# Fetching two expert units with one transfer, into two neighbouring places of the weight ring

## The chip, the cores and the metric

The kernel runs on one core of a Trainium2 chip. The metric is the device time of one execution in microseconds: 1444.06 us as the median of three runs (1443.55 to 1444.11). TensorE (PE in the profile) multiplies, PEld is its weight load, VectorE is DVE, ScalarE is ACT, GpSimd is POOL, and SyncE (SP) does nothing here but issue the weight transfers, in one fixed order. A transfer is spread over 16 DMA engines, each of which serves 8 of the 128 partitions.

## The reference

Two model blocks run one after the other on 256 tokens of width 1024, all in float32. The first block has two layers, each a mixer (windowed attention, then a gated linear recurrence) followed by a mixture of experts; the second block has an "even" and an "odd" mixer. The change touches the mixture of experts alone, which every layer of the first block ends with:

```python
def expert_choice_moe(x, w_router, w_gate_up, w_down):        # 16 experts, each takes 32 tokens
    aff = softmax(x @ w_router)
    gates, idx = top_k(swapaxes(aff, 1, 2), 32)
    xs = x[idx]                                                # (16, 32, 1024)
    g, u = split(einsum('becd,edf->becf', xs, w_gate_up), 2)   # w_gate_up: 16 x 1024 x 2048
    out = einsum('becf,efd->becd', silu(g) * u, w_down) * gates  # w_down: 16 x 1024 x 1024
    return zeros_like(x).at[idx].add(out)
...
x = layer_norm(ALPHA * x + ffn, ln_ffn_g[layer], ln_ffn_b[layer])
```

Each expert brings 8 MB of gate and up weights and 4 MB of down weights, which are used for 32 tokens and never again: 16 experts in two layers make 384 MB.

## The kernel before, in words

**Units and places.** All large weights travel as units of 4096 floats a partition, 16 KB x 128 partitions = 2 MB. They land in a ring of eight places (`B.slot[0]` to `[7]`) with a ninth, the spare, further up in memory. An expert has six units: `gu{layer}_{e}_0` to `_3` hold two rows a partition of its gate and up weights each, `down{layer}_{e}_0` and `_1` half of its down weights each. `units()` (L270) writes the whole program's list of (unit, place, unit that was there before). In layer 0 the experts use places 0 to 7 in turn from a certain unit on, in layer 1 all nine.

**SP.** `loads()` (L540) walks through that list. For each unit SP waits until the unit that was in the place is free (`("free", before)`, told by the last matmul that reads it) and then issues one transfer (L566), which raises the semaphore `slot{n}_filled`. The down weights of expert 15 are cut in four pieces of 512 KB each (4 KB a partition), with a semaphore for each piece (L555). What SP issues behind the experts is, in layer 0, the weights of the recurrent mixer (`lru2`, `lru3`, `rgate`, ...), and in layer 1 those of the even mixer (`even_narrow`, `even_qk`, `even_v`, `even_gg`).

**TensorE.** `experts_tensor()` does the experts in order. For each of the four `gu` units it waits for `("arrived", name)`, multiplies (L1408, 16 matmul rows of the profile) and frees the unit. Then come silu on ScalarE (L1762), the product with the other half on VectorE (L1646), two transposes on TensorE (L1420), the copy of their result (L1771), and the down units (L1438, 32 rows of the profile each). After every fourth expert the outputs are added into the tokens (L1455).

**Expert 15.** Here the token sums are put straight into PSUM: ahead of its third and ahead of its fourth `gu` unit TensorE multiplies x by the identity (L1401, 4 rows), which in the program's order stands between the units. The down product is `last_outs_tensor()` (L1461):

```python
self.idle_products_tensor(K[5], 2)      # L415, keeps TensorE at work
pieces(0, range(PACK))                  # four pieces of down 0, L1474, each waits for its own arrival
pieces(1, (0,))                         # first piece of down 1
back(0)                                 # L1483, needs the copied result of down 0
pieces(1, range(1, PACK))               # the other three pieces of down 1
self.idle_products_tensor(K[5], 2)
back(1)
```

After `back(1)` the layer norm closes the layer (L1686 to L1716), and the next mixer starts from its result.

Of the kernel before, what the change touches and what calls it, by code (L numbers as in the profile page):

```python
# [14 lines left out]
P = 128  # L15
D = 1024
S = 256
H = S // P
T = D // P
DEPTH = 2  # L20
# [3 lines left out]
UNIT = 4096  # L24
SLOTS = 8
SPARE = SLOTS
# [11 lines left out]
NE = 16  # L38
# [91 lines left out]
def laid_out(w):  # L130

    rows = lambda a, c0, c: a.reshape(P, T, -1)[:, :, c0:c0 + c].reshape(P, T * c)
    out = {"u_ada": np.stack([np.stack([rows(w["ada_w_2"][layer], c * 512, 512) for c in range(NA)]) for layer in range(DEPTH)])}
    down = w["moe_w_down"].reshape(DEPTH, NE, 2, 2, P, 2, D)
    out["u_down"] = down[:, 0:NE - 1].transpose(0, 1, 2, 4, 3, 5, 6).reshape(DEPTH, NE - 1, 2, P, UNIT)
# [133 lines left out]

def units():  # L270
# [32 lines left out]
    for layer in range(DEPTH):  # L303
        experts = expert_units(layer)
        occupant[SPARE] = "lru1" if layer else None
        ring = []
        for c, i in FIRST_UNITS[layer]:
            slot = SPARE if i == SPARE else turn[i]
            if c is None:
                put(next(experts), slot)  # L310
                ring.append(slot)
            else:
                put(f"ada{layer}{c}", slot)
        state["slots"], state["at"] = ring if layer else [slot for slot in ring if slot != SPARE], 0
        for name in experts:
            put(name)
        if layer == 0:
            first = [state["slots"][(state["at"] + i) % SLOTS] for i in range(SLOTS)]
            for name, i in (("lru2", 0), ("lru2_hi", 1), ("lru3", 2), ("lru3_hi", 3), ("rgate", 4), ("igate", 5), ("lru0", 6),
                            ("lru0_hi", 0), ("decay_room", 1), ("lru1", 2), ("lru1_hi", 3), ("lru_out0", 7), ("lru_out1", 4)):  # L320
                put(name, first[i])
            turn = first
# [22 lines left out]
class Program:  # L345
# [195 lines left out]
    def loads(self):  # L541
# [5 lines left out]
        for name, slot, before in B.units:  # L547
            if name.endswith("_hi") or name == "decay_room":
                continue
            if before is not None:  # L550
                sp.wait_ge(*sig.after("free", before))
            if name.startswith("down") and name.split("_")[1] == str(NE - 1):
# [29 lines left out]

    def unit_parts(self, name, slot):
# [6 lines left out]
        if name.startswith("down"):  # L590
# [3 lines left out]
            return [(slot, d["u_down"][layer][e][k])]  # L594
# [2537 lines left out]
def buffers(nc, ctx):  # L3132
# [16 lines left out]
    B.slot, B.slot_r = (list(s) for s in zip(*[M.take_both(f"weight_ring{i}", UNIT) for i in range(SLOTS)]))  # L3149
# [172 lines left out]
```

## Time and profile before

| | us |
|---|---|
| median of 3 runs | 1444.06 |
| the profiled execution, its own time | 1444.1 |
| span of its trace | 1442.7 |
| TensorE busy | 1115.7 (77%) |
| VectorE busy | 468.5 (32%) |
| ScalarE busy | 319.8 (22%) |
| SP's DMA queue, share of 16 engines | 81.6% |

The page of the profile cuts the span into 40 slices of 36 us. The line PE gives TensorE's busy share in tenths, the line DMA that of the 16 DMA engines, and the line GB/s what they moved. The expert stages are the two long stretches with 427 to 428 GB/s, roughly 290 to 580 us for layer 0 and 740 to 1158 us for layer 1. A row of the timeline gives start, duration, engine, line, operation, what it writes and reads, and in square brackets how long the engine had been idle and what ended that.

### The profile page before, as it was taken

To read this page: it belongs to the slowest core of one execution; us is meant where nothing else is said; L and a number is where in the kernel's file an instruction comes from. 1 tells how busy PE (TensorE), PEld (TensorE's weight loads), DVE (VectorE), ACT (ScalarE), POOL (GpSimd) and SP (SyncE) were. 2 spreads that over 40 slices of the span, in tenths; PEclk is the share of its full clock that TensorE was granted. 3 is DMA by queue.
4 is the path that set the end of the run, shared out by engine and by line. 5 is a ranking of instruction groups with operands and counts; after the bars stand their busy time and mean duration, and the time that the engine had idled before them with its cause. 6 is when DMAs were issued, how large, how long until landed. Compare 5 with 4: busy or idle time off the path is not lost.

```text
span 1442.7 us, 19524 instructions
## 1 busy us (share of the span) xinstructions
PE 1115.7 (77%) x8573; PEld 628.4 (44%) x8573; DVE 468.5 (32%) x948; ACT 319.8 (22%) x610; POOL 87.9 (6%) x116
## 2 busy tenths in 40 slices
PE   8999766588485566999985656656665799989998
PEld 7656312263132111897641211112111289644897
DVE  5536202201110100777720100100100078564874
ACT  4512110000310000374210000000000056443540
POOL 2311100000000000050120000000000010000100
PEclk9999968899688868999997878888877899999999
DMA  9948999999999999848999999999999963214720
GB/s 377 394 175 336 419 430 427 427 428 426 428 427 427 428 428 422 369 172 350 411 376 428 428 427 427 428 427 427 428 427 427 422 272 145 88 45 161 276 108 30
DMA packets 42700, 501.29 MB, mean 347 GB/s; under 512 B 6398, under 2 KB 7892, under 8 KB 13432
## 3 DMA queue, kind: packets, MB, share of 16 engines
q1 hardware_dynamic: 37440, 492.78, 81.6%
q10 hardware_dynamic: 3112, 5.96, 1.2%
q8 instruction: 68, 1.11, 0.3%
q0 software_dynamic: 2064, 1.30, 0.3%
q14 instruction: 16, 0.13, 0.0%
HBM read 498.92 MB, written 1.10 MB: 347 GB/s over the span
## 4 chain that ended last, share of the span: by engine, by line
DMA 44%; PE 38%; DVE 8%; ACT 5%; SPq 2%; issue 1%; POOL 1%; DVEq 0%; ACTq 0%; POOLq 0%
DMA weight_ring<-in_moe_w_gate_up 29%; DMA weight_ring<-in_u_down 11%; PE bank L1408 6%; PE bank L369 5%; PE bank L632 3%; PE bank L1438 3%; PE bank L370 3%; PE bank L371 3%; PE bank L372 3%; DMA weight_ring<-in_u_ctx_kv 2%; SPq L555 2%; DMA weight_ring<-in_u_last 2%; PE bank L1060 1%; PE bank L1856 1%; DVE weight_ring_rounded L410 1%
## 5 line engine op out<-in xcount | busy, mean ns | idle before, releaser
L1408 PE MATMUL bank<-weight_ring,expert_tokens 128*32 128x512 f32 x1952 | 295.2, 739 | 172.9 <-DMA weight_ring<-in_moe_w_gate_up 167.9
L1408 PEld LDWEIGHTS bank<-weight_ring,expert_tokens 128*32 128x32 f32 x1952 | 62.7, 123 | 380.0 <-DMA weight_ring<-in_moe_w_gate_up 214.8
L1438 PE MATMUL bank<-weight_ring,actT 128*32 128x256 f32 x1760 | 138.0, 471 | 54.8 <-DMA weight_ring<-in_u_down 45.9
L1646 DVE TENSOR_TENSOR act<-silu,bank 128x256 f32<-128x256 f32 x32 | 13.4, 420 | 407.8 <-ACT silu L1762 407.8
L1438 PEld LDWEIGHTS bank<-weight_ring,actT 128*32 128x32 f32 x1760 | 64.2, 131 | 121.2 <-DMA weight_ring<-in_u_down 53.0
L1762 ACT ACTIVATE silu<-bank 128x256 f32<-128x256 f32 x32 | 12.3, 384 | 454.9 <-PE bank L1408 454.9
L1660 DVE COPY expert_outs<-bank 32x256 f32<-32x256 f32 x60 | 25.1, 418 | 226.1 <-PE bank L1438 225.1
L410 DVE TENSOR_TENSOR weight_ring_rounded<-weight_ring,weight_ring_rounded 128x1024 fp32r<-128x1024 f32 (+1 forms) x76 | 89.2, 1234 | 14.0 <-ACT weight_ring_rounded L394 13.8
L394 ACT CAST weight_ring_rounded<-weight_ring 128x1024 fp32r<-128x1024 f32 (+1 forms) x72 | 69.9, 1044 | 19.0 <-DMA weight_ring<-in_u_qkv 8.9
L1779 ACT COPY expert_outs<-bank 32x256 f32<-32x256 f32 x60 | 21.8, 364 | 204.4 <-PE bank L1438 203.7
L524 POOL TENSOR_TENSOR norm_rstd<-norm_var,minus_half 128x1 f32<-128x1 f32 x12 | 12.1, 1008 | 844.1 <-DVE norm_var L1695 646.8
L1420 PE MATMUL bank<-ident,act 128*128 128x128 f32 x64 | 17.5, 361 | 40.2 <-DVE act L1646 40.2
L415 PE MATMUL bank<-ident 128*128 128x128 f32 x340 | 44.3, 284 | 4.6 <-DMA ident<-in_k_ident 3.7
L415 PEld LDWEIGHTS bank<-ident 128*128 128x128 f32 x340 | 40.9, 196 | 7.8 <-DMA ident<-in_k_ident 3.7
L1420 PEld LDWEIGHTS bank<-ident,act 128*128 128x128 f32 x64 | 10.1, 206 | 74.1 <-DVE act L1646 74.1
L369 PE MATMUL bank<-weight_ring,even_yT 128*128 128x512 f32 x64 | 29.3, 598 | 0.4 <-DVE even_yT L2551 0.4
L370 PE MATMUL bank<-even_h_hi_rounded,weight_ring_rounded 128*128 128x256 f32 x96 | 27.9, 290 | 1.6 <-DVE weight_ring_rounded L410 1.6
L369 PE MATMUL bank<-weight_ring,attention_out 128*128 128x512 f32 x64 | 28.1, 594 | 0.0
L369 PE MATMUL bank<-weight_ring,r 128*128 128x512 f32 x64 | 27.7, 593 | 0.2 <-DVE r L1961 0.2
L1856 PE MATMUL bank<-convolved,weight_ring 128*128 128x256 f32 x128 | 27.8, 379 | 0.0
L370 PE MATMUL bank<-odd_h_hi_rounded,weight_ring_rounded 128*128 128x256 f32 x96 | 27.3, 285 | 0.0
L1455 PE MATMUL bank<-expert_outs,back 128*128 128x512 f32 x48 | 23.4, 618 | 4.9 <-DVE expert_outs L1660 4.0
(527 smaller groups left out, 1859.5 us busy)
## 6 DMA issues: line engine op xcount, KB each, us to landing
weight_ring<-in_moe_w_gate_up SPq DMA_DIRECT2D x122, 2048.0 KB, 36.8
weight_ring<-in_u_down SPq DMA_DIRECT2D x55, 2048.0 KB, 36.5
weight_ring<-in_u_ada SPq DMA_DIRECT2D x9, 2048.0 KB, 7.9
weight_spare<-in_moe_w_gate_up SPq DMA_DIRECT2D x6, 2048.0 KB, 39.9
weight_spare<-in_u_down SPq DMA_DIRECT2D x5, 2048.0 KB, 40.7
weight_ring<-in_u_last SPq DMA_DIRECT2D x16, 512.0 KB, 33.3
weight_ring<-in_u_lru SPq DMA_DIRECT2D x4, 2048.0 KB, 22.0
weight_spare<-in_u_ada SPq DMA_DIRECT2D x3, 2048.0 KB, 12.4
```

The source lines that it names most:

```text
L369: return self.pe.matmul(out, sh, mh, start=start, stop=stop)
L370: self.pe.matmul(out, sl, mh, start=start, stop=False)
L371: self.pe.matmul(out, sh, ml, start=False, stop=False)
L372: return self.pe.matmul(out, sh, mh, start=False, stop=stop)
L394: a.copy(hi[:, c], raw[:, c]).then_inc(*sig.tell("weights_rounded", ("rounded", name, i)))
L410: v.tensor_tensor(lo[:, c], raw[:, c], hi[:, c], ALU.subtract).then_inc(*sig.tell("weights_split", ("weights", name, i)))
L415: self.pe.matmul(bank[:, 0:P], self.B.ident, self.B.ident, start=True, stop=True)
L555: sp.dma_start(dst[:, i], src[:, i]).then_inc(*sig.tell(f"last{name[-1]}{i}_loaded", ("arrived", name, i), by=16))
L632: last = pe.matmul(out, *operands, start=(parts == self.HIGH and t == 0 and first), stop=(parts == self.WEIGHTS_REST and t == T - 1), skip ...
L1408: last = pe.matmul(up[CAP * j:CAP * (j + 1), :], B.xs[:, t, e * CAP:(e + 1) * CAP], w[:, t % 2, :, j, :], start=(t == 0), stop=(t == T - 1))
L1438: last = pe.matmul(K[3][CAP * q:CAP * (q + 1), 0:QC], B.actT[i][:, s, j * CAP:(j + 1) * CAP], w[:, jj, s, q, :], start=(j == 0 and s == 0) ...
L1856: last = pe.matmul(self.lru_bank(job)[:, ff * S:(ff + 1) * S], w[:, z * LB + n, at:at + P], B.xc[:, 2 * n + c], start=(c == 0), stop=(c == 1))
```

## The change

From expert 8 of layer 0 and expert 5 of layer 1 on, the units of an expert are fetched two at a time: `gu_0` with `gu_1`, `gu_2` with `gu_3`, `down_0` with `down_1`. Only the down weights of expert 15 keep their pieces. One transfer brings 32 KB a partition, into places 2n and 2n+1, which are now two halves of one buffer (`B.slot_pair`); SP waits until both places are free, and both units have arrived when the one transfer has. To keep that possible, `units()` deals out the places in pairs from there on (the first pair of neighbours among the four places that are next), and takes the spare out of the ring of layer 1. The down weights lie in memory so that both halves of a partition's row follow each other. There are 23 such transfers in layer 0 and 32 in layer 1, 55 in all for 110 units.

```diff
-    out["u_down"] = down[:, 0:NE - 1].transpose(0, 1, 2, 4, 3, 5, 6).reshape(DEPTH, NE - 1, 2, P, UNIT)
+    out["u_down"] = down[:, 0:NE - 1].transpose(0, 1, 4, 2, 3, 5, 6).reshape(DEPTH, NE - 1, P, 2 * UNIT)
...
+PAIRS_FROM = (8, 5)
+def in_pair(name):
+    if name[0:2] not in ("gu", "do"):
+        return False
+    layer, e, k = (int(i) for i in name.lstrip("guodwn").split("_"))
+    return e >= PAIRS_FROM[layer] and k % 2 == 0 and not (name.startswith("down") and e == NE - 1)
...
-        for name in experts:
-            put(name)
+        queue, names = ring if layer else [slot for slot in ring if slot != SPARE], list(experts)
+        while names:
+            near = queue[0:4]
+            pairs = [slot for slot in near if slot % 2 == 0 and slot != SPARE and slot + 1 in near]
+            if in_pair(names[0]) and SPARE in queue:
+                queue.remove(SPARE)
+                continue
+            taken = [pairs[0], pairs[0] + 1] if in_pair(names[0]) and pairs else queue[0:1]
+            for slot in taken:
+                put(names.pop(0), slot)
+                queue.remove(slot)
+                queue.append(slot)
...
+            if i and in_pair(B.units[i - 1][0]) and slot % 2 and slot == B.units[i - 1][1] + 1:
+                continue
             if before is not None:
                 sp.wait_ge(*sig.after("free", before))
+            if in_pair(name) and slot % 2 == 0 and slot < SPARE and B.units[i + 1][1] == slot + 1:
+                other, _, other_before = B.units[i + 1]
+                if other_before is not None:
+                    sp.wait_ge(*sig.after("free", other_before))
+                src = self.pair_source(name)
+                sp.dma_start(B.slot_pair[slot // 2], src).then_inc(*sig.tell(f"slot{slot}_filled", ("arrived", name), ("arrived", other), by=16))
+                continue
...
+    def pair_source(self, name):
+        layer, e, k = (int(i) for i in name.lstrip("guodwn").split("_"))
+        if name.startswith("gu"):
+            return self.d["moe_w_gate_up"][layer][e].rearrange("(p t) n -> p (t n)", t=T)[:, 2 * k * D * 2:2 * k * D * 2 + 2 * UNIT]
+        return self.d["u_down"][layer][e]
...
+    B.slot_pair, rounded = (list(s) for s in zip(*[M.take_both(f"weight_ring{i}", 2 * UNIT) for i in range(SLOTS // 2)]))
+    B.slot, B.slot_r = ([both[i // 2][:, i % 2 * UNIT:(i % 2 + 1) * UNIT] for i in range(SLOTS)] for both in (B.slot_pair, rounded))
```

The first place is TensorE at the end of layer 0's experts, from the down product of expert 14 to that of expert 15. In the kernel before, 83 and 85 in the names are places 4 and 5, and 75 is place 0:

```order
L1401 MATMUL bank<-x_tokens,ident 128x512 x2
L1408 MATMUL bank<-weight_ring_83,expert_tokens 32x512 [waits slot4_filled]
L1408 MATMUL bank<-weight_ring_83,expert_tokens 32x512 x7
L1401 MATMUL bank<-x_tokens,ident 128x512 x2
L1408 MATMUL bank<-weight_ring_85,expert_tokens 32x512 [waits slot5_filled]
L1408 MATMUL bank<-weight_ring_85,expert_tokens 32x512 x7
L1420 MATMUL bank<-ident,act_139 128x128 [waits acts]
```

In the changed kernel 79 is the buffer of places 4 and 5 together, and the lines have moved by 36:

```order
L1437 MATMUL bank<-x_tokens,ident 128x512 x2
L1444 MATMUL bank<-weight_ring_79,expert_tokens 32x512 [waits slot4_filled]
L1444 MATMUL bank<-weight_ring_79,expert_tokens 32x512 x7
L1437 MATMUL bank<-x_tokens,ident 128x512 x2
L1444 MATMUL bank<-weight_ring_79,expert_tokens 32x512 x8
L1456 MATMUL bank<-ident,act_131 128x128 [waits acts]
```

TensorE's order is the same; the fourth unit's wait is gone, since its arrival is now that of the third, and the product of x with the identity still stands between the two.

The second place is SP at the end of layer 1's experts. In the kernel before, 85 and 75 are places 5 and 0, 89 is 7, 81 is 3, 77 is 1, 83 is 4 and 79 is 2:

```order
L566 DMA weight_ring_85<-in_moe_w_gate_up 128x4096 [waits experts_up]
L566 DMA weight_ring_75<-in_moe_w_gate_up 128x4096 [waits experts_down]
L566 DMA weight_ring_89<-in_moe_w_gate_up 128x4096 [waits experts_down]
L566 DMA weight_ring_81<-in_moe_w_gate_up 128x4096 [waits experts_up]
L555 DMA weight_ring_77<-in_u_last 128x1024 [waits experts_up]
L555 DMA weight_ring_83<-in_u_last 128x1024 [waits experts_up]
...
L566 DMA weight_ring_75<-in_u_even_narrow 128x3584 [waits experts_up]
L566 DMA weight_ring_77<-in_u_even_qk 128x4096 [waits experts_down]
L566 DMA weight_ring_79<-in_u_even_v 128x4096
L566 DMA weight_ring_89<-in_u_even_gg 128x4096 [waits experts_up]
```

In the changed kernel 81 is the buffer of places 6 and 7, 77 that of 2 and 3, 75 that of 0 and 1:

```order
L579 DMA weight_ring_81<-in_moe_w_gate_up 128x8192 [waits experts_down]
L579 DMA weight_ring_77<-in_moe_w_gate_up 128x8192 [waits experts_up]
L584 DMA weight_ring_75<-in_u_last 128x1024 [waits experts_up]
L584 DMA weight_ring_75<-in_u_last 128x1024 x3
...
L595 DMA weight_ring_75<-in_u_even_narrow 128x3584 [waits experts_down]
L595 DMA weight_ring_75<-in_u_even_qk 128x4096 [waits experts_down]
L595 DMA weight_ring_77<-in_u_even_v 128x4096 [waits experts_up]
L595 DMA weight_ring_81<-in_u_even_gg 128x4096
```

The last four gate and up units of layer 1 are two transfers. `even_narrow` went into the place of a gate and up unit of expert 15 and now goes into that of `down1_15_0`, so SP waits for the last down product's first half ahead of it; `even_qk` went into the place of `down1_15_0` and now goes into that of `down1_15_1`. In layer 0 every unit keeps its place.

## Rows read from the trace of the kernel before

**Rows 1.** The page: slices of 36 us, SP's queue, the chain's shares.
```profile
DMA  9948999999999999848999999999999963214720
GB/s 377 394 175 336 419 430 427 427 428 426 428 427 427 428 428 422 369 172 350 411 376 428 428 427 427 428 427 427 428 427 427 422 272 145 88 45 161 276 108 30
q1 hardware_dynamic: 37440, 492.78, 81.6%
DMA 44%; PE 38%; DVE 8%; ACT 5%; SPq 2%; issue 1%; POOL 1%; DVEq 0%; ACTq 0%; POOLq 0%
```
**Rows 2.** Busy time by windows, in layer 1; columns in the first line.
```profile
core 0: us, PE busy (x) PEld busy (x) DVE busy (x) ACT busy (x) POOL busy (x), PEclk, DMA share, GB/s
1000.00:1100.00 100.00, 62.32 (x476) 19.34 (x467) 7.78 (x16) 5.93 (x16) 0.00 (x0) 0.78 1.01 428
```
**Rows 3.** Timeline of TensorE, layer 1: two gate and up units, two experts apart.
```profile
1013.72 3.48 PE L1408 MATMUL bank<-weight_ring,expert_tokens 128*32 128x512 f32 x16 [3.05 <-DMA weight_ring<-in_moe_w_gate_up]
...
1072.43 3.64 PE L1408 MATMUL bank<-weight_ring,expert_tokens 128*32 128x512 f32 x16 [1.88 <-DMA weight_ring<-in_moe_w_gate_up]
```
**Rows 4.** Timeline, end of layer 0's experts.
```profile
571.31 1.98 PE L1401 MATMUL bank<-x_tokens,ident 128*128 128x512 f32 x4
...
574.39 1.92 PE L1408 MATMUL bank<-weight_ring,expert_tokens 128*32 128x512 f32 x16 [1.10 <-DMA weight_ring<-in_moe_w_gate_up]
...
578.88 2.55 PE L1474 MATMUL bank<-weight_ring,actT 128*32 128x128 f32 x80
...
581.58 1.96 PE L1483 MATMUL bank<-expert_outs,back 128*128 128x512 f32 x4
...
583.48 1.73 PE L1474 MATMUL bank<-weight_ring,actT 128*32 128x128 f32 x48
...
584.56 0.38 PEld L1474 LDWEIGHTS bank<-weight_ring,actT 128*32 128x32 f32 x16 [0.27 <-DMA weight_ring<-in_u_last]
...
585.14 0.71 PE L415 MATMUL bank<-ident 128*128 128x128 f32 x4
```
**Rows 5.** Chain that ended last, same stretch: start, us, what.
```profile
574.39 1.97 PE bank L1408 x16
578.95 1.93 PE bank L1474 x64
...
588.30 1.32 DVE x_tokens L1709 x2
```
**Rows 6.** Timeline, end of layer 1's experts and start of the even mixer.
```profile
1145.89 1.93 PE L1408 MATMUL bank<-weight_ring,expert_tokens 128*32 128x512 f32 x16 [0.58 <-DMA weight_ring<-in_moe_w_gate_up]
...
1152.39 0.33 SPq L566 DMA_DIRECT2D weight_ring<-in_u_even_qk  x1
...
1156.28 0.65 PE L1474 MATMUL bank<-weight_ring,actT 128*32 128x128 f32 x16 [0.62 <-DMA weight_ring<-in_u_last]
...
1157.56 0.65 PE L1474 MATMUL bank<-weight_ring,actT 128*32 128x128 f32 x16 [0.63 <-DMA weight_ring<-in_u_last]
...
1158.13 0.71 PE L415 MATMUL bank<-ident 128*128 128x128 f32 x4
...
1161.83 1.78 ACT L394 CAST weight_ring_rounded<-weight_ring 128x896 fp32r<-128x896 f32 x2 [3.03 <-DMA weight_ring<-in_u_even_narrow]
...
1164.88 1.06 ACT L2094 ACTIVATE flat<-x_tokens 128x1024 f32<-128x1024 f32 x1 [1.27 <-DVE x_tokens L1716]
```
**Rows 7.** DMA issues: count, KB each, median us from issue to landing.
```profile
weight_ring<-in_moe_w_gate_up SPq DMA_DIRECT2D x122, 2048.0 KB, 36.8
...
weight_ring<-in_u_even_out SPq DMA_DIRECT2D x2, 2048.0 KB, 7.7
```
**Rows 8.** Timeline of TensorE: expert products after idle times of about 2 us.
```profile
398.96 5.37 PE L1408 MATMUL bank<-weight_ring,expert_tokens 128*32 128x512 f32 x32
...
528.90 3.54 PE L1408 MATMUL bank<-weight_ring,expert_tokens 128*32 128x512 f32 x16 [2.36 <-DMA weight_ring<-in_moe_w_gate_up]
...
955.00 3.24 PE L1408 MATMUL bank<-weight_ring,expert_tokens 128*32 128x512 f32 x16 [2.01 <-DMA weight_ring<-in_moe_w_gate_up]
...
1052.78 1.92 PE L1408 MATMUL bank<-weight_ring,expert_tokens 128*32 128x512 f32 x16 [2.09 <-DMA weight_ring<-in_moe_w_gate_up]
```

More of the change, by code:

```diff
@@ L313, in units @@
                 put(f"ada{layer}{c}", slot)
-        state["slots"], state["at"] = ring if layer else [slot for slot in ring if slot != SPARE], 0
-        for name in experts:
-            put(name)
+        queue, names = ring if layer else [slot for slot in ring if slot != SPARE], list(experts)
[10 more added lines that the diff above has]
+                queue.append(slot)
         if layer == 0:
-            first = [state["slots"][(state["at"] + i) % SLOTS] for i in range(SLOTS)]
+            first = queue
             for name, i in (("lru2", 0), ("lru2_hi", 1), ("lru3", 2), ("lru3_hi", 3), ("rgate", 4), ("igate", 5), ("lru0", 6),
@@ L546, in loads @@
             sp.dma_start(B.x[:, half, :], x_rows[:, half, :]).then_inc(*sig.tell(f"x{half}_loaded", ("x", "input", half), by=16))
-        for name, slot, before in B.units:
+        for i, (name, slot, before) in enumerate(B.units):
             if name.endswith("_hi") or name == "decay_room":
+                continue
+            if i and in_pair(B.units[i - 1][0]) and slot % 2 and slot == B.units[i - 1][1] + 1:
                 continue
@@ L593, in unit_parts @@
                 return [(slot.rearrange("p (j n) -> p j n", j=PACK), d["u_last"][layer][k].rearrange("j p n -> p j n"))]
-            return [(slot, d["u_down"][layer][e][k])]
+            return [(slot, d["u_down"][layer][e][:, k * UNIT:(k + 1) * UNIT])]
         if name.startswith("ada"):
@@ L3148, in buffers @@
     ring = M.at
-    B.slot, B.slot_r = (list(s) for s in zip(*[M.take_both(f"weight_ring{i}", UNIT) for i in range(SLOTS)]))
+    B.slot_pair, rounded = (list(s) for s in zip(*[M.take_both(f"weight_ring{i}", 2 * UNIT) for i in range(SLOTS // 2)]))
+    B.slot, B.slot_r = ([both[i // 2][:, i % 2 * UNIT:(i % 2 + 1) * UNIT] for i in range(SLOTS)] for both in (B.slot_pair, rounded))
     room = M.at
```

## The prediction

> **What bounds the kernel now.** I read the page first. In its slices the DMA engines stand at nine tenths or more in both expert stages, at 427 to 428 GB/s, slice after slice, and the chain that ended last is 44% DMA [rows 1]. The reader is to see that this figure is the same with the clock granted to TensorE high or low, so it is a ceiling of the transfers. The window table says the same of one stage: in 100 us of layer 1 TensorE is busy 62 us at a mean granted clock of 0.78, the DMA share is 1.01 and the rate 428 GB/s [rows 2]. So in there TensorE waits for each unit as it lands. The timeline gives the pace: two gate and up units that lie 12 units apart both begin when their DMA ends, 58.71 us apart, or 4.8925 us for 2 MB [rows 3].
>
> A stage that is bound by transfers is paid for at its two ends as well. At the end of layer 0's experts the last gate and up unit begins at 574.39 when it lands. The eight pieces of the last down product land behind it, the last at 584.56, and TensorE ends 0.6 us after that, at 585.14 [rows 4]. Between these two moments it is nearly the engine that is late: the chain that ended last goes through the unit at 574.39, the down product at 578.95 and on to the norm at 588.30, without a DMA [rows 5]. So the time from the landing of the last gate and up unit to the end of the last down product is full. In layer 1 the same stretch runs from 1145.89 to 1158.13, with its last piece at 1157.56; there the pieces came late and TensorE waited for them [rows 6]. This tail is where I look for what the pairs cost.
>
> **The change part by part.**
>
> *The transfers.* 110 units become 55 transfers of twice the size. Their price comes from two lengths that the trace has. A piece with 4 KB a partition takes 1.271 us: eight of them between 574.39 and 584.56 [rows 4]; the last two of layer 1 are 1.28 us apart [rows 6]. A unit with 16 KB a partition takes 4.8925 us [rows 3]. Both have 128 rows and one signal. So three pieces' worth of bytes cost 4.8925 - 1.271 = 3.62 us, one costs 1.207, and 1.271 - 1.207 = 0.064 us is what a transfer costs beside its bytes (0.076 from the 1.28). The trace has no transfer with 32 KB a partition. On the same line it takes 8 x 1.207 + 0.064 = 9.72 us against 9.785 for two units, which saves 0.064. That makes 23 x 0.064 = 1.5 us in layer 0 and 32 x 0.064 = 2.0 in layer 1: 3.5 us, or 4.2 by 0.076. The ends: nothing is saved, if a row of 32 KB is cut into two of the old ones; and 110 x 0.064 = 7.0 us (8.4 by 0.076) if all that exceeds the bytes goes. A loss I exclude, since the rate rises with the row from 4 to 16 KB and bytes and engines stay. I take 3.5, the line through both rows.
>
> The Trainium skill ("DMA: Bandwidth & Descriptors", section "Where 436 GB/s comes from") gives a ceiling of 435 GB/s on the SBUF side. By it a unit can't take less than 4.82 us and the gain is 8.0 us at most, as an estimate from that page; the two rows put the ceiling at 434.
>
> *The longer waits of SP.* A pair is issued when both places are free, so later than its first unit was. Behind it on SP stand all further transfers, and TensorE waits for those. What hides this is the queue: a unit lands 36.8 us after its issue, seven and a half units behind the front [rows 7]. With pairs, three of four places-of-two are still in flight or queued when one has landed, 29 us of transfers, while TensorE needs for a landed pair two units of at most 3.64 [rows 3] and, for a down pair, about 2 us of silu and transposes before it: some 10 us. The queue doesn't run dry, with 9 places or with the 8 that layer 1 keeps. Price 0. Without that cover it would be several us for every pair.
>
> *The tail of each layer.* This is what no longer overlaps. The third unit of expert 15 was done while the fourth came in. Now both land together, at the moment at which the fourth landed. Behind that landing TensorE does the third unit (1.92), the product of x with the identity (1.98), which stands between the two in its order, and only then the fourth, from whose start to the down product there are 578.88 - 574.39 = 4.49 us [rows 4]. So the down product starts 1.92 + 1.98 + 4.49 = 8.39 us after the landing instead of 4.49. From there, with all pieces landed, the rows give the sum back 2.70 us later, the last three pieces 4.60 later and 48/80 of 2.55 = 1.53 us long: it ends 6.13 us after its start [rows 4]. Layer 0: 574.39 + 8.39 + 6.13 = 588.91 instead of 585.14, 3.8 us later. Layer 1: 1145.89 + 14.52 = 1160.41 instead of 1158.13, 2.3 us later, since there TensorE had waited for pieces [rows 6]. Both lie on the path: the norms and all that follows start there [rows 5]. Sum 6.05 us. What follows moves with it: the recurrent mixer is TensorE's, and layer 1's stream of transfers dips at its start (376 GB/s in that slice) because places come free late [rows 1].
>
> *The clock in the tail.* 9.72 us ahead of the last pair the pair before it lands. 32 rows of expert products after an idle time take 5.37 us, partly at the low clock [rows 8], and the product with the identity 1.98; then TensorE idles 2.4 us. After such idle times the rows go both ways: a unit takes 3.54 us after 2.36 idle, 3.24 after 2.01, but 1.92 after 2.09 [rows 8]. The slow ones are at 1.2 GHz. If the third unit meets that, the tail is 1.6 us longer. The ends are 0 and 3.2 us for the two layers. I take it in one of the two: 1.6.
>
> *The even mixer's weights.* `even_narrow` now waits for the first half of the last down product: 1145.89 + 8.39 + 64/80 of 2.55 = 1156.3. A 2 MB transfer issued to an empty queue lands after 7.7 us [rows 7], so by 1164.0, and the cast of 1.78 us ends by 1165.8. ScalarE's next row needs the normed tokens, which move from 1164.88 to 1167.2 [rows 6]. So it is hidden, with over 1 us to spare: price 0, and 2.2 us if that cover were gone. `even_qk` likewise moves with the end of the last product.
>
> Sum: -3.5 + 6.05 + 1.6 = +4.15 us on the profiled execution's own 1444.1 (its span is 1442.7, 1.4 us lie around it): 1448.2 us. The median is 1444.06, the same time for this purpose.
>
> **The rivals.**
>
> *Rows of 32 KB are cut in two.* Then the transfers don't get cheaper, while waits and tail stay. For it: no row of over 16 KB is in the trace. Against it: nothing there shows a cut either. 1444.1 + 6.05 + 1.6 = 1451.8.
>
> *The whole overhead goes.* If what exceeds the bytes is hidden inside longer rows, the gain is 7.0 to 8.4 and the time 1443.4 to 1444.8. For it: the rate of rows 2 is within 1.5% of the line's ceiling of 434. Against it: the overhead is as large in absolute terms for 16 KB as for 4 KB, by construction of my line only, since two lengths can't test it.
>
> *Faster: each transfer has a fixed time that the queue doesn't hide.* A 2 MB transfer on an empty queue takes 7.7 us instead of 4.89 [rows 7], so 2.8 us are fixed. If a tenth of that showed in every transfer, 55 fewer would save 15.4 us: 1436.4. It decides from 0.19 us a pair on, where it outweighs the tail, the clock and 2.9 us. Against it: the same overhead sits in the pieces, and there all of it comes to 0.064 us. The Trainium skill (same page, section "Anatomy of one DMA — SWDGE (gpsimd) path") has about 2.0 us fixed for each transfer beside bytes over 436 GB/s. By that sum 55 transfers would be worth 110 us, as an estimate from that page; it is told for GpSimd's path and one transfer at a time, and the steady 4.89 us of rows 3 disagree with it for a full queue.
>
> **How the numbers follow.** 0.2% or 2.9 us is what a measurement of this kernel can tell from no change. My forecast with its three clocks has 0.64: none low (a quarter of it) 1446.6, one 1448.2, two 1449.9; the first counts as the same, the others as slower. By itself it spans 1445.9 to 1449.9. The cut rows have 0.11 (slower), the whole overhead 0.15 (same), the fixed time 0.08 (faster), and 0.02 is left for what I don't see. Slower is 0.48 + 0.11 = 0.59, and with half of the rest 0.60; same is 0.16 + 0.15, with the other half 0.32; faster 0.08. The range reaches from the whole overhead, 1443.4, to the cut rows, 1451.9; outside are the fixed time and little else.
>
> **What would show it.** SP's queue had 144 packets a transfer, 128 rows and 16 signals: 260 transfers make the 37440 of rows 1. It should have 37440 - 55 x 144 = 29520; 36560 says that rows are cut. Pairs should begin 9.72 us apart where there were 9.785, at some 431 GB/s. At both tails one wait for DMA should be followed by third unit, identity product and fourth unit without a gap, the down product should start 8.4 us after that wait (10 at the low clock), and no piece should be waited for. ScalarE's first cast of `even_narrow` should end before the normed tokens come. I am wrong if the DMA share falls below 1 within the expert stages, if the stretch between the last pair's landing and the end of the last down product is as short as it was, or if the pace gains more than 0.1 us a pair.

## The result, and the profile after

The changed kernel takes 1447.35 us, the median of 10 runs (1445.38 to 1449.92), beside 1444.08 us for the kernel before on the same chip (10 runs, 1443.55 to 1445.18). The ratio is 1.0021 with a 95% interval of 1.0013 to 1.0028: slower by 0.2%. The forecast was 1448.2 us, 1443.4 to 1451.9, slower with 0.60. The profiled execution took 1447.64 us with a span of 1446.3; of before it was 1444.1 with 1442.7. A second measurement, beside three of the experiments, gave 1445.92 us and a ratio of 1.0014, 1.0005 to 1.0023; why the two medians differ is told below.

The page of the changed kernel, as in [rows 1]:
```profile
DMA  9948999999999999748989999999999963213720
GB/s 377 393 175 336 421 427 428 428 427 432 429 433 431 428 432 421 335 161 353 416 371 427 429 433 429 433 433 430 430 430 433 380 270 150 82 51 157 278 109 30
q1 hardware_dynamic: 29664, 492.78, 81.1%
DMA 43%; PE 41%; DVE 8%; ACT 5%; issue 1%; POOL 1%; SPq 0%; DVEq 0%; ACTq 0%; POOLq 0%
```
Two things are to be seen. In the slices in which pairs run throughout the rate is 428 to 433 GB/s, a little above the 426 to 428 of the same slices in [rows 1]. And the chain has given a point of its share from DMA to PE, and lost the 2% that it spent at SP's queue. The packets of q1 fell by 7776, which is 54 x 144: 54 pairs were formed, 31 in layer 1 and 23 in layer 0, and no row was cut. The prediction had counted 55; units 0 and 1 of expert 5 in layer 1 find no two neighbouring places that are next in turn and stay single.

Windows, with the columns of [rows 2]; the second and third are the third gate and up unit of the last expert in layer 0 and in layer 1, to be read with the timelines below:
```profile
1000.00:1100.00 100.00, 60.06 (x460) 21.77 (x464) 6.94 (x14) 5.21 (x14) 0.00 (x0) 0.81 1.00 431
...
573.20:575.10 1.90, 1.85 (x16) 0.42 (x16) 0.00 (x0) 0.00 (x0) 0.00 (x0) 1.00 1.03 412
1145.80:1149.10 3.30, 3.28 (x17) 0.72 (x18) 0.00 (x0) 0.00 (x0) 0.00 (x0) 0.59 1.02 407
```
In the same 100 us as in [rows 2] the DMA share is still 1.00 and the rate 431 instead of 428 GB/s, so transfers bound this stage as before and nothing starves. The Trainium skill ("DMA: Bandwidth & Descriptors", section "Where 436 GB/s comes from") says that transfers between HBM and SBUF are bound at about 358 GB/s on the HBM side, which is half of what two cores share there, and 435 holds for the fabric. The trace of this kernel, which runs on one core, disagrees on the first: 431 GB/s come out of HBM, near the second.

The timeline of TensorE in layer 1, two pairs that lie six pairs apart, and then the end of the experts and the start of the even mixer:
```profile
1077.91 5.34 PE L1444 MATMUL bank<-weight_ring,expert_tokens 128*32 128x512 f32 x32 [4.55 <-DMA weight_ring<-in_moe_w_gate_up]
...
1136.19 5.28 PE L1444 MATMUL bank<-weight_ring,expert_tokens 128*32 128x512 f32 x32 [4.68 <-DMA weight_ring<-in_moe_w_gate_up]
...
1145.82 3.14 PE L1444 MATMUL bank<-weight_ring,expert_tokens 128*32 128x512 f32 x16 [2.42 <-DMA weight_ring<-in_moe_w_gate_up]
1148.88 2.42 PE L1437 MATMUL bank<-x_tokens,ident 128*128 128x512 f32 x4
1151.23 1.92 PE L1444 MATMUL bank<-weight_ring,expert_tokens 128*32 128x512 f32 x16
...
1155.73 2.39 PE L1510 MATMUL bank<-weight_ring,actT 128*32 128x128 f32 x80
...
1161.77 0.71 PE L435 MATMUL bank<-ident 128*128 128x128 f32 x4
...
1166.10 1.78 ACT L414 CAST weight_ring_rounded<-weight_ring 128x896 fp32r<-128x896 f32 x2 [3.65 <-DMA weight_ring<-in_u_even_narrow]
1168.51 1.06 ACT L2130 ACTIVATE flat<-x_tokens 128x1024 f32<-128x1024 f32 x1 [0.63 <-DVE x_tokens L1752]
```
Six pairs take 58.28 us, so one takes 9.713 where two units of [rows 3] took 9.785: 0.072 us less a pair. At 1145.82 one wait for DMA is followed by the third unit, the identity product and the fourth unit without a gap, as foretold, and no piece of the last down product is waited for, where [rows 6] has waits of 0.6 us. From the landing to the end of the last down product 15.95 us pass (1145.82 to 1161.77), 12.24 before [rows 6]. The third unit took 3.14 us at a mean granted clock of 0.59, where 0.5 is 1.2 GHz. ScalarE's cast still comes ahead of the normed tokens, by 0.63 us.

The end of layer 0's experts in the same trace, which answers to [rows 4]:
```profile
552.32 5.35 PE L1474 MATMUL bank<-weight_ring,actT 128*32 128x256 f32 x64 [3.16 <-DMA weight_ring<-in_u_down]
563.57 6.58 PE L1444 MATMUL bank<-weight_ring,expert_tokens 128*32 128x512 f32 x32 [5.91 <-DMA weight_ring<-in_moe_w_gate_up]
...
573.25 1.92 PE L1444 MATMUL bank<-weight_ring,expert_tokens 128*32 128x512 f32 x16 [1.19 <-DMA weight_ring<-in_moe_w_gate_up]
...
581.51 2.39 PE L1510 MATMUL bank<-weight_ring,actT 128*32 128x128 f32 x80
...
587.56 0.71 PE L435 MATMUL bank<-ident 128*128 128x128 f32 x4
```
The pair lands 1.14 us earlier than the last unit did before (573.25 against 574.39), and the work behind it ends 2.42 us later (587.56 against 585.14). The stretch from the landing to the end of the last down product grew from 10.75 to 14.31 us, here at the full clock.

### The profile page after: what moved, and what is told of

Same layout as the page of the kernel before. It is cut to its first block, busy times and chain, and to the rows that moved or that the text cites. A ratio compares the mean times of both kernels' runs of the same rounds, so it can differ in the third digit from the quotient of the medians.

```text
span 1446.3 us, 19521 instructions
## 1 busy us (share of the span) xinstructions
PE 1117.5 (77%) x8573; PEld 645.6 (45%) x8573; DVE 468.2 (32%) x948; ACT 320.0 (22%) x610; POOL 88.1 (6%) x116
## 4 chain that ended last, share of the span: by engine, by line
DMA 43%; PE 41%; DVE 8%; ACT 5%; issue 1%; POOL 1%; SPq 0%; DVEq 0%; ACTq 0%; POOLq 0%
DMA weight_ring<-in_moe_w_gate_up 31%; DMA weight_ring<-in_u_down 9%; PE bank L1444 9%; PE bank L389 5%; PE bank L1474 3%; PE bank L668 3%; PE bank L390 3%; PE bank L391 3%; PE bank L392 3%; DMA weight_ring<-in_u_ctx_kv 2%; PE bank L1096 1%; PE bank L1892 1%; DVE weight_ring_rounded L430 1%; PE bank L981 1%; DMA weight_ring<-in_u_qkv 1%
## 5 line engine op out<-in xcount | busy, mean ns | idle before, releaser
L1444 PE MATMUL bank<-weight_ring,expert_tokens 128*32 128x512 f32 x2000 | 308.7, 765 | 177.6 <-DMA weight_ring<-in_moe_w_gate_up 173.4
L1444 PEld LDWEIGHTS bank<-weight_ring,expert_tokens 128*32 128x32 f32 x2000 | 73.4, 132 | 391.1 <-issue 233.7
L1474 PE MATMUL bank<-weight_ring,actT 128*32 128x256 f32 x1888 | 152.2, 489 | 64.3 <-DMA weight_ring<-in_u_down 59.1
L1474 PEld LDWEIGHTS bank<-weight_ring,actT 128*32 128x32 f32 x1888 | 78.7, 138 | 129.5 <-issue 87.5
## 6 DMA issues: line engine op xcount, KB each, us to landing
weight_spare<-in_u_ada SPq DMA_DIRECT2D x3, 2048.0 KB, 12.2
```

The lines of the kernel that those rows point to most:

```text
L1444: last = pe.matmul(up[CAP * j:CAP * (j + 1), :], B.xs[:, t, e * CAP:(e + 1) * CAP], w[:, t % 2, :, j, :], start=(t == 0), stop=(t == T - 1))
L1474: last = pe.matmul(K[3][CAP * q:CAP * (q + 1), 0:QC], B.actT[i][:, s, j * CAP:(j + 1) * CAP], w[:, jj, s, q, :], start=(j == 0 and s == 0) ...
```

## The experiments

The theory after the result: each pair saves about 0.07 us by its longer rows; at the end of each layer the two last gate and up units land together, and TensorE has one unit and one identity product more to do behind that landing; the clock adds 1.6 us to a tail in some executions. The rivals are that the saving sits in the number of transfers, or in the new layout and the eight places; and that the loss sits in waits in mid-stream. Every kernel was timed in turn with the kernel before on the same chip; its median there was 1444.55 us (20 runs) beside the first four experiments below, 1444.32 (23) beside the next three and the one without pairs, and 1444.47 (33) beside pairs from the first expert on, the two with one tail and the changed kernel once more.

### The last two units single

```
-    return ... and not (name.startswith("down") and e == NE - 1)
+    return ... and not (e == NE - 1 and (name.startswith("down") or k == 2))
```


> The changed kernel, but the last two gate and up units of expert 15 are fetched one by one in both layers, as before; 52 pairs are left. Theory (each pair saves about 0.07 us of transfer, and what costs is the tail of each layer, where the third unit of expert 15 waits for the fourth): the tails take what they took before, so 1444.1 - 52 x 0.07 = 1440.4 us, faster than both kernels, with the down product 4.5 us after the last gate and up unit lands. Rival (the cost sits in the waits for two places or in the smaller ring of layer 1): about 1447, as the changed kernel.

Measured: 1441.43 us, ratio 0.9978 (0.9969 to 0.9988): faster than both kernels. Taking two of 54 pairs away wins 5.9 us against the changed kernel's first median, and 4.5 against its second. So the loss sits at the ends of the layers and not in mid-stream. It came out 1 us above the expectation. The trace of layer 0:
```profile
562.79 5.56 PE L1444 MATMUL bank<-weight_ring,expert_tokens 128*32 128x512 f32 x32 [5.44 <-DMA weight_ring<-in_moe_w_gate_up]
...
573.96 1.92 PE L1444 MATMUL bank<-weight_ring,expert_tokens 128*32 128x512 f32 x16
...
584.50 0.71 PE L435 MATMUL bank<-ident 128*128 128x128 f32 x4
```
The pair ahead, units 0 and 1 of the last expert, still lands as one. By the pace of 4.89 us two units after it land 9.8 us later, by 572.6, but TensorE comes to the last only at 573.96 and waits for nothing: it is 1.4 us behind.

### Only the last two units paired

```
-    return e >= PAIRS_FROM[layer] and ...
+    return e == NE - 1 and k == 2 and name.startswith("gu")
```


> The kernel before, but the last two gate and up units of expert 15 are fetched as one pair in both layers; no other pair. Theory (the tail costs): the pair lands when the fourth unit landed, the down product starts 8.3 to 10 us behind it instead of 4.5, so 1444.1 + 3.8 + 2.3 and up to 3 us of low clock: 1450 to 1453 us. Rival (the tail is covered by the pieces that land behind it): 1444.

Measured: 1448.99 us, 1.0031 (1.0019 to 1.0042), with 37296 packets: one pair, in layer 0 alone, since in layer 1 no neighbouring places were next in turn. The expectation was for two, so its number doesn't apply. For one layer it says that a single pair out of 260 transfers costs 4.4 us. In the trace the third unit meets the low clock after an idle time of 5.94 us and the tail ends 4.9 us later than in [rows 4]:
```profile
574.46 3.22 PE L1444 MATMUL bank<-weight_ring,expert_tokens 128*32 128x512 f32 x16 [5.94 <-DMA weight_ring<-in_moe_w_gate_up]
...
590.05 0.71 PE L435 MATMUL bank<-ident 128*128 128x128 f32 x4
```
The six runs span 3.0 us (1447.49 to 1450.51). The slowest third unit in these traces, 3.62 us, is 1.7 longer than the fastest, so the clock of one paired tail doesn't span them alone; something else changes from run to run as well.

### TensorE kept busy ahead of the last pair

Ten idle products with the identity, 20 rows of the profile, are added ahead of the wait for the third unit.
```
+                if e == NE - 1 and k == 2:
+                    self.idle_products_tensor(K[5], 10)
                 pe.wait_ge(*sig.after("arrived", name))
```


> The changed kernel with ten products of the identity with itself ahead of TensorE's wait for the third unit of expert 15, in both layers: 1.2 us of work in an idle time of 1.2 to 2.4 us. Theory (TensorE's clock, high or low when the last pair lands, makes the tail and its spread from run to run): the third unit takes 1.92 us, the median falls by 1 to 1.5 us to about 1446.2, and the runs lie within 2 us of each other instead of 4.5. Rival (the spread comes from the transfers): median about 1447.4 and the same spread.

Measured: 1447.45 us (1446.85 to 1448.61 in 11 runs), 1.002 (1.0011 to 1.0029). The spread fell from the 4.5 us of the changed kernel's first measurement to 1.8 us, as expected; the median was expected at 1446.2 and didn't fall.
```profile
573.02 1.92 PE L1446 MATMUL bank<-weight_ring,expert_tokens 128*32 128x512 f32 x16
...
587.34 0.71 PE L435 MATMUL bank<-ident 128*128 128x128 f32 x4
...
1136.55 5.86 PE L1446 MATMUL bank<-weight_ring,expert_tokens 128*32 128x512 f32 x32 [4.37 <-DMA weight_ring<-in_moe_w_gate_up]
...
1147.77 1.92 PE L1446 MATMUL bank<-weight_ring,expert_tokens 128*32 128x512 f32 x16 [1.22 <-DMA weight_ring<-in_moe_w_gate_up]
...
1162.07 0.71 PE L435 MATMUL bank<-ident 128*128 128x128 f32 x4
```
Both tails ran at the full clock: 14.32 and 14.30 us. But the last pair of layer 1 landed 11.22 us after the one before it, where the changed kernel has 9.63 (1136.19 to 1145.82). So 1.6 us are given away in the transfers, as much as the clock gives back. Such a stop is no matter of this kernel alone: the changed one has one of the same size in layer 0 (552.32 to 563.57, 11.25 us for one pair), and the kernel before has one too (last section). What causes it, and whether the added products moved or added one in all runs, was not tested. That the clock makes a part of the spread fits this run; that it makes all of it is not shown, and that keeping it up pays is not shown by this kernel.

### Two rows in one transfer

The two places of a pair stand 16 bytes apart, so that a transfer of 4 MB has two rows of 16 KB a partition instead of one of 32.
```
-                sp.dma_start(B.slot_pair[slot // 2], src)...
+                sp.dma_start(B.slot_pair[slot // 2].rearrange("p (k n) -> p k n", k=2)[:, :, 0:UNIT], src.rearrange(...))...
...                                                (the buffers grow by the gap)
```


> The changed kernel with 16 bytes between the two places of a pair, so that one transfer brings two rows of 16 KB a partition: half the transfers of before, but as many rows. Theory that the row costs (about 8 ns beside its bytes): pairs land 9.77 to 9.79 us apart as two single units did, the 54 x 0.07 us are gone, and the time is about 1450.8. Rival, that the transfer costs (its signal, its issue): pairs land 9.71 us apart and the time is that of the changed kernel, 1447.4.

Measured: 1453.14 us (5 runs), 1.0059 (1.0045 to 1.0072), 36576 packets, which is 37440 less 54 x 16: the signals fell, the rows stayed.
```profile
994.99 5.34 PE L1445 MATMUL bank<-weight_ring,expert_tokens 128*32 128x512 f32 x32 [3.39 <-DMA weight_ring<-in_moe_w_gate_up]
...
1141.87 5.34 PE L1445 MATMUL bank<-weight_ring,expert_tokens 128*32 128x512 f32 x32 [4.44 <-DMA weight_ring<-in_moe_w_gate_up]
...
1151.59 2.61 PE L1445 MATMUL bank<-weight_ring,expert_tokens 128*32 128x512 f32 x16 [2.46 <-DMA weight_ring<-in_moe_w_gate_up]
...
1167.54 0.71 PE L436 MATMUL bank<-ident 128*128 128x128 f32 x4
```
Fifteen pairs take 146.88 us (994.99 to 1141.87), 9.79 each, as long as two units took before (9.785): half as many transfers win nothing, longer rows win the 0.07. Whether the shift of 16 bytes costs something of its own was not tested; it would have to cancel a gain from fewer transfers to within 0.01 us a pair. The time is 2.3 us above the expectation, and 1.6 of that is that both tails met the low clock in the trace, where the changed kernel's had one: 15.95 us each (574.70 to 590.65 in layer 0). By the stretches before, 10.75 and 12.24, that is 5.2 + 3.7 = 8.9 us and no gain: 1453.4.

### Both identity products first

```
-                if e == NE - 1 and k >= 2:
-                    for c in range(2): ... (the half k - 2)
+                if e == NE - 1 and k == 2:
+                    for half in range(H):
+                        for c in range(2): ... (both halves)
```


> The change, with both 512-column identity products of the last expert issued ahead of the wait for its third gate/up unit, instead of one there and one between the two units. TensorE stands idle in that wait anyway (1.19 and 2.42 us in the changed kernel's trace), so the theory, that the tails of both layers are bounded by what TensorE has left to do after the pair's landing, expects each tail shorter by one identity product, 1.9 us, if the wait covers it: 1447.3 - 2 to 3.8 = 1443.5 to 1445.3. From the last pair's landing to the last L435 14.3 falls to 12.4 us (14.0 where the clock is low). The rival, that the tail is set by the order of landings or by VectorE's sums, expects no change: 1447.

Measured: 1441.97 us (1441.41 to 1442.72 in 11 runs), 0.9983 (0.9974 to 0.9992): 4.0 to 5.4 us faster than the changed kernel's two medians, with all its pairs. The expectation was 1443.5 to 1445.3, so this is 1.5 us below its fast end.
```profile
568.34 3.70 PE L1438 MATMUL bank<-x_tokens,ident 128*128 128x512 f32 x8
572.76 3.64 PE L1445 MATMUL bank<-weight_ring,expert_tokens 128*32 128x512 f32 x32 [0.72 <-DMA weight_ring<-in_moe_w_gate_up]
...
585.01 0.71 PE L435 MATMUL bank<-ident 128*128 128x128 f32 x4
...
1143.36 3.64 PE L1445 MATMUL bank<-weight_ring,expert_tokens 128*32 128x512 f32 x32 [0.66 <-DMA weight_ring<-in_moe_w_gate_up]
...
1155.61 0.71 PE L435 MATMUL bank<-ident 128*128 128x128 f32 x4
```
TensorE works in the idle time and has 3.64 us to do behind the landing: both stretches are 12.25 us instead of 14.3. That is 2.05 a tail, 4.1 in both. The idle time is down to 0.7 us, and both tails run at the full clock. The expectation had at most 1.9 us a tail and kept the low clock of the changed kernel's trace, 1.6 us, in the time. The rest of the sum agrees too: 54 x 0.072 = 3.9 us won, 12.25 - 10.75 = 1.5 lost in layer 0 and nothing in layer 1 (12.25 against 12.24), so 1444.3 - 2.4 = 1441.9.

### The whole last expert single

```
-    return ... and not (name.startswith("down") and e == NE - 1)
+    return ... and e < NE - 1
```


> The change, but the whole last expert of each layer comes in single transfers (50 pairs). Theory: the pairs gain 50 x 0.072 = 3.6 us and no tail pays, so 1444.5 - 3.6 = 1440.9, and the L0 tail ends before the 584.50 of the kernel where only the last two units are single, because its first two units no longer land together and leave TensorE 1.4 us behind. Rival, that what a pair makes late in front of the last units does not count: 52 to 50 pairs loses 0.15 us, 1441.6, no earlier L0 tail.

Measured: 1440.52 us (7 runs), 0.9971 (0.996 to 0.9983), so 3.80 us for 50 pairs, 0.076 each. The last units wait for DMA again and the tails are short:
```profile
573.92 1.92 PE L1444 MATMUL bank<-weight_ring,expert_tokens 128*32 128x512 f32 x16 [0.59 <-DMA weight_ring<-in_moe_w_gate_up]
...
584.75 0.71 PE L435 MATMUL bank<-ident 128*128 128x128 f32 x4
...
1143.22 1.92 PE L1444 MATMUL bank<-weight_ring,expert_tokens 128*32 128x512 f32 x16 [1.06 <-DMA weight_ring<-in_moe_w_gate_up]
...
1155.50 0.71 PE L435 MATMUL bank<-ident 128*128 128x128 f32 x4
```
10.83 and 12.28 us, against 10.75 and 12.24 before. The sum expected 1440.9. That the end in layer 0 itself would come before 584.50 was wrong: the trace's last unit landed late enough that it came at 584.75.

### Pairs from expert 2 on

```
-PAIRS_FROM = (8, 5)
+PAIRS_FROM = (2, 2)      (and the last expert single, as above)
```


> The kernel with the whole last expert single, and pairs from expert 2 of both layers: 77 pairs instead of 50, 21 of the 27 new ones in the first layer. Theory of a saving per 32 KB row of 0.072 us: 27 x 0.072 = 1.9 us more, 1440.9 - 1.9 = 1439.0. Rival, that a pair asks for two free places at once and the transfers stand still where work beside the experts (the context's projections) holds places or TensorE: 1 to 6 us lost in the first layer around the context's units, 1440 to 1446; the trace then shows idle DMA there.

Measured: 1438.61 us (1437.98 to 1438.8 in 5 runs), 0.9957 (0.9944 to 0.9969), the fastest of all and 0.4% below the kernel before. The 27 further pairs win 1.91 us, 0.071 each. q1 has 26352 packets, 77 x 144 fewer than before. The rival's loss of 1 to 6 us around the context's units isn't there.

### Pairs from the first expert on

```
-PAIRS_FROM = (8, 5)
+PAIRS_FROM = (0, 0)      (and the last expert single)
```


> Pairs from expert 0 of both layers, the whole last expert single: 83 pairs that the program's list shows, against 77 of the kernel with pairs from expert 2, all of them where the ada units and the mixers' weights still stand among the experts' units. Theory: 6 x 0.072 = 0.4 us, 1438.2 if no transfer waits longer for its two places. Rival: near the beginning of the experts places come free late, and a pair waits for the later of two: 1 to 5 us lost, 1439.6 to 1443.6.

Measured: 1445.58 us (11 runs), 1.0009 (1.0 to 1.0018): 7 us slower than with expert 2, beyond the rival's 1 to 5. The windows at the start of layer 1's experts and SP's issues show where. Windows of the kernel with pairs from expert 2:
```profile
710.00:730.00 20.00, 19.35 (x173) 13.84 (x166) 11.37 (x26) 4.02 (x6) 0.00 (x0) 1.00 0.78 311
730.00:750.00 20.00, 18.11 (x229) 8.16 (x231) 6.74 (x15) 3.17 (x8) 7.01 (x14) 1.00 1.04 441
```
The same windows with pairs from expert 0:
```profile
710.00:730.00 20.00, 19.36 (x198) 13.67 (x190) 12.27 (x29) 3.43 (x5) 0.00 (x0) 1.00 0.71 282
730.00:750.00 20.00, 14.71 (x165) 7.24 (x167) 5.90 (x13) 3.03 (x7) 2.59 (x5) 0.92 0.75 307
```
SP's issues there, with pairs from expert 2, and then from expert 0 with SP's waits between 705 and 760 us (L214 issues them; in total, how often, the longest):
```profile
722.78 2.04 SPq L595 DMA_DIRECT2D weight_ring<-in_u_down  x2
726.21 7.77 SPq L595 DMA_DIRECT2D weight_ring<-in_moe_w_gate_up  x2
```
```profile
711.15 11.17 SPq L595 DMA_DIRECT2D weight_ring<-in_moe_w_gate_up  x2
734.64 0.33 SPq L579 DMA_DIRECT2D weight_ring<-in_u_down  x1
...
SPq L214 <- PE bank L1474: 22.9, 2, 12.2
```
The two down units went out by 724.82 one after the other; as a pair they go at 734.64, after a wait of 12.2 us for the down product (L1474) that frees the later place, and all else stands behind them on SP. The share of 0.75 says that the queue ran dry. In these 40 us 20 x 29 + 20 x 134 GB/s, 3.3 MB, are not moved: 7.6 us at 430 GB/s, about the loss. The prediction's cover for the longer waits holds only where the places are all filled ahead.

### No pairs, eight places

Pairs are not formed, each unit has its own transfer, the spare place is still given up and the rows of the down weights lie as the change has them.
```
-            taken = [pairs[0], pairs[0] + 1] if in_pair(names[0]) and pairs else queue[0:1]
+            taken = queue[0:1]
...                                                (SP's branch for pairs is switched off)
```


> The layout alone: the expert units rotate through eight places without the spare one from the same experts on, down weights lie in memory as the change lays them, and every unit has a transfer of its own. Theory: places and layout are neither a gain nor a loss; 4.89 us a unit and the tails as in the kernel before: 1444.1 to 1445.5. Rival, that the ninth place had covered waits: some us more, idle DMA in the stretch; or that the other order of the down rows in memory is what brought the gain of the pairs: 1440.9.

Measured: 1444.4 us (11 runs), 1.0002 (0.9993 to 1.0011). Layout and places are worth nothing either way; in the slices of the expert stages the rate is 426 to 428 GB/s as in [rows 1].

### One tail at a time

Pairs as in the change, but with the last expert of the one layer single; first layer 0's tail is paired, then layer 1's.
```
+    single = NE - 1 if layer == 1 else NE        (layer == 0 in the second kernel)
+    return ... and e < single and ...
```


> The change, but the last expert of the second layer comes in single transfers (52 pairs), so only the first layer's tail pays. The prediction's term for that tail is 3.8 us: 1440.5 (whole last expert single in both layers) - 2 x 0.072 + 3.8 = 1444.2. Rival: the two tails pay alike, (7.1 us between that kernel and the changed one, the saving of four pairs taken in) / 2 = 3.5 us, 1443.9; or the first layer's tail had a lag of 1 us before the change already and pays less than the second: 2.5 us, 1442.9.

> The mirror image: the last expert of the first layer single, only the second layer's tail pays (52 pairs). The prediction's term for it is 2.3 us, and 3.9 where the clock falls in the pause before the third unit (1.6 us): 1440.5 - 0.14 + 2.3 = 1442.7, or 1444.3 with the low clock. Rival, as for the mirror image: tails alike, 1443.9; or all of the rest, 4.6 us, 1445.0.

Measured: 1444.57 us (11 runs), 1.0 (0.9991 to 1.0009), with layer 0's tail paired, and 1443.34 us (11 runs), 0.9994 (0.9985 to 1.0003), with layer 1's. Against the kernel before these are +0.10 and -1.13 us; with the last expert single in both layers it was -3.80, and two pairs more win 0.14. So layer 0's tail costs 0.10 + 3.80 + 0.14 = 4.0 us and layer 1's 2.8, some of it the clock. "All of the rest" falls: it asked for 1442.9 in the first kernel and 1445.0 in the second, both outside the intervals. "Tails alike", 1443.9, lies inside both, 1.3 us either way, so the times alone don't exclude it; the stretches speak against it, since at the full clock 14.31 us stand in place of 10.75 in layer 0 and of 12.24 in layer 1, 3.6 and 2.1 us more. One trace has the low clock in layer 0, the other the full one in layer 1:
```profile
573.11 3.50 PE L1445 MATMUL bank<-weight_ring,expert_tokens 128*32 128x512 f32 x16 [2.83 <-DMA weight_ring<-in_moe_w_gate_up]
...
588.98 0.71 PE L436 MATMUL bank<-ident 128*128 128x128 f32 x4
```
```profile
1142.04 1.92 PE L1445 MATMUL bank<-weight_ring,expert_tokens 128*32 128x512 f32 x16 [2.37 <-DMA weight_ring<-in_moe_w_gate_up]
...
1156.35 0.71 PE L436 MATMUL bank<-ident 128*128 128x128 f32 x4
```
The stretches are 15.87 and 14.31 us: the idle time ahead of them differs little (2.83 and 2.37), and the third unit takes 3.50 us in the one and 1.92 in the other.

### The changed kernel once more

> The changed kernel once more, on the chip of the three others, as a base for the tails: 1447.35, spread over some 4 us where TensorE's clock in the two tails differs from execution to execution.

Measured: 1445.92 us (11 runs), 1.0014 (1.0005 to 1.0023). Of the 21 runs of the changed kernel from both measurements 8 lie between 1445.3 and 1445.9 us, 11 between 1447.1 and 1447.9, one between these and one at 1449.9. The means of the two groups, 1445.6 and 1447.4, lie 1.9 us apart, and the single run 2.5 above; the low clock adds 1.6 to a tail. The execution traced here took 1447.50 us and has the low clock in layer 1 alone, as the one of the first measurement:
```profile
1145.64 3.62 PE L1444 MATMUL bank<-weight_ring,expert_tokens 128*32 128x512 f32 x16 [2.68 <-DMA weight_ring<-in_moe_w_gate_up]
```
So two executions of the middle group have one low tail each. That the lower group has none and the highest run two fits the times, but no such execution was traced, and the stops of 1.5 us in the transfers, told above, are of the same size. Whether a median falls into the first or the second group is chance.

## Why the prediction was right, point by point

- **The transfers.** A row of 32 KB stays whole and lies on the line of the 4 and the 16 KB rows. The term was 55 x 0.064 = 3.5 us; measured were 54 x 0.072 = 3.9, and the kernels with 50 and 77 pairs give 0.076 and 0.074 a pair, and the 27 between them 0.071. The 4 KB pieces had allowed 0.064 to 0.076, and the value taken was the lower end. The rival with cut rows fell with the packets. The one in which the whole overhead goes fell with the pace: 0.072 of the 0.128 to 0.152 that two units carry were won. The one with a fixed time for each transfer fell with the two rows in one transfer, which won nothing.
- **The longer waits of SP.** Price 0 held from expert 8 and 5 on: the DMA share is 1.00. It holds from expert 2 on too, and not from expert 0 on in layer 1, where it costs 7 us.
- **The tails.** The step that decided the sign. Foretold were 14.52 us from the landing, measured 14.31 at the full clock: the down product starts 8.26 us after the landing and not 8.39 (573.25 to 581.51), since each row begins a little before the one ahead of it has ended and the prediction added whole durations, and from there to its end 6.05 us pass and not 6.13. That makes 3.6 + 2.1 = 5.6 us instead of 6.05. Taking the last pair away wins it back, and doing one unit's neighbour work earlier wins 4.1 of it.
- **The clock in the tail.** Foretold for one tail of two; both traced executions have it in layer 1 and not in layer 0. The forecast's three cases were 1446.6, 1448.2 and 1449.9. The two groups of times lie 1.0 and 0.8 us below the first two, 0.4 by the saving and 0.4 by the tails, and the single highest run is at the third; only the middle one is traced. That the first median fell into the middle group, where the forecast stood, was luck: it is 0.2% above the kernel before, at the edge of what the prediction called slower, and the second, 0.1% above, the prediction would have called the same.
- **The even mixer's weights.** Hidden, as foretold, with 0.6 us to spare instead of over 1.
- **Two figures off in the prediction.** 427 to 428 GB/s "slice after slice" are 426 to 430 in [rows 1], and the 55 pairs were 54; neither moves the sum by 0.1 us.

The sum with the measured terms at the full clock is -3.9 + 5.6 = +1.7, and with one low tail, 1.65 us more, +3.4. Measured were +3.3 and +1.5 us.

## What to carry to other kernels

In a stage bound by transfers a larger transfer pays a little with each use, and costs once at the end, where the work on its first half no longer overlaps with the arrival of its second: make the last ones small. Begin with large ones only where their places are all free in good time, since one that waits for the later of two places holds up the whole queue. And work that needs no transfer belongs ahead of the last wait, not between the two products behind it.

## What the runs showed of the hardware that was not expected

After nearly the same idle time ahead of a paired tail TensorE's clock was at either level: the third unit took 1.92 us after 2.37 us idle (layer 1's tail alone paired), and 2.6 to 3.6 us after 2.35 to 2.83 (a mean granted clock of 0.59 over the 3.3 us of the changed kernel's first trace). With the idle time at 0.7 us, or filled with products, both traced tails ran at the full clock, and the runs of a kernel lay within 1.3 and 1.8 us instead of 4.5.

And in a queue that is full a transfer comes 1.5 us late here and there: 11.2 us lie between two pairs instead of 9.7, in kernels with and without added products. Pairs are not the cause, since the kernel before has such a stop too, 6.38 us between two units that come 4.89 apart elsewhere:
```profile
538.60 3.28 PE L1408 MATMUL bank<-weight_ring,expert_tokens 128*32 128x512 f32 x16 [2.98 <-DMA weight_ring<-in_moe_w_gate_up]
544.98 2.83 PE L1408 MATMUL bank<-weight_ring,expert_tokens 128*32 128x512 f32 x16 [3.10 <-DMA weight_ring<-in_moe_w_gate_up]
```
What stops it stays open.
